# Attention as one pipeline over all units of all heads, with no copies of the operands

### What is the reference?

```python
def gqa_attend(q, k, v):                      # 8 query heads, 2 kv heads, d = 128
    b, lq, hq, d = q.shape
    qg = q.reshape(b, lq, ATT_KV_HEADS, hq // ATT_KV_HEADS, d)
    s = jnp.einsum('bqhgd,bkhd->bhgqk', qg, k).astype(F32) * (d ** -0.5)
    p = jax.nn.softmax(s, axis=-1).astype(v.dtype)
    return jnp.einsum('bhgqk,bkhd->bqhgd', p, v).reshape(b, lq, hq, d)

def finish(o, z):                             # 512 latent queries, 768 keys
    b, l = o.shape[:2]
    return (o.reshape(b, l, ATT_Q_DIM) * jax.nn.silu(z)) @ w_out

def one_block(qs):                            # differential attention, 4 heads, d = 64
    a1, a2 = qs
    s1 = jnp.einsum('bhqd,bhkd->bhqk', a1, k1_all).astype(F32_2) * scale
    s2 = jnp.einsum('bhqd,bhkd->bhqk', a2, k2_all).astype(F32_2) * scale
    p = jax.nn.softmax(s1, axis=-1) - lam * jax.nn.softmax(s2, axis=-1)
    return jnp.einsum('bhqk,bhkv->bqhv', p.astype(v_all.dtype), v_all)
```

### Which lines change?

`attend` no longer loops over heads. One software pipeline runs over all units (a unit is 128 queries of one head, with both maps where there are two): in step i TensorE makes the scores of unit i, the transposes of unit i-2 and the product with the values of unit i-3. The copies of queries, keys and values are gone and the matmuls read the originals. The product with the values is made for each unit, with 128 columns, into its quarter of a PSUM bank that alternates between heads, and the values stay the stationary operand. The transposed probabilities have two buffers of one unit. For two maps the scores of a unit are waited for and signalled together, and their matmuls alternate between the maps. ScalarE's order is: copy out unit i-2, then exponential of unit i. VectorE's is: maxima of unit i, division of unit i-1, and a finished head one step after its last product. The functions that call `attend` are unchanged. Removed lines of the function shown above are mostly left out.

```diff
@@ -1336,130 +1336,132 @@
     nc = k.nc
     QT, HALF = LAT // P, TOK // 2
-    units = QT * maps
+    heads = outer * inner
+    units = heads * QT
     with ExitStack() as c:
         sem = lambda n: c.enter_context(nc.semaphore(f"{name}_{n}"))
         sb = lambda n, s: c.enter_context(nc.sbuf_tensor(f"{name}_{n}", s, FP32))
-        qs, ks, vs = sb("qs", [P, LAT]), sb("ks", [P, TOK]), sb("vs", [P, NC6, P])
         prob = sb("prob", [P, 2, maps, TOK])
-        pt = sb("pt", [P, NC6, LAT])
...
+        pt = sb("pt", [P, 2, NC6, P])
+        mx, bias, total, recip, weight = (sb(n, [P, units * maps]) for n in ("mx", "bias", "total", "recip", "weight"))
+        scored, mx_ready, bias_ready, exp_ready, recip_ready, weight_ready, scaled, prob_ready = (
+            sem(n) for n in "scored mx bias exp recip weight scaled prob".split())
         turned, pt_ready, mixed, out_ready = (sem(n) for n in "turned pt mixed out".split())
         block = c.enter_context(nc.Block())
...
-                with eng.Fori(0, inner) as j:
...
+        def kv_of(j):
+            return (j // QT) // inner if shared_kv else j // QT
+        def bank_of(j, m):
+            return 2 * ((j * maps + m) % 2)
         @block.tensor
         def _(pe):
...
-                        pe.wait_ge(exp_ready, h * units + (u - 1))
...
+            def score(j):
+                h, qt = j // QT, j % QT
+                if j:
+                    pe.wait_ge(exp_ready, (j - 1) * maps + maps if maps == 2 else j - 1)
+                for b in range(2):
                     for m in range(maps):
...
-                pe.wait_ge(pt_ready, h * QT + QT)
...
+                        rows = slice(64 * m, 64 * m + 64) if maps == 2 else slice(0, P)
+                        last = nc.tensor.matmul(k.ps[:, bank_of(j, m) + b, 0:HALF], q[rows, h, qt * P:(qt + 1) * P],
+                                                kk[rows, kv_of(j), b * HALF:(b + 1) * HALF], start=True, stop=True)
+                last.then_inc(scored, 1)
+            def turn(j):
+                pe.wait_ge(prob_ready, j + 1)
+                if j:
+                    pe.wait_ge(pt_ready, j)
                 for ch in range(NC6):
-                    last = nc.tensor.matmul(k.ps[:, 6, :], vs[:, ch, :], pt[:, ch, :], start=(ch == 0), stop=(ch == NC6 - 1))
+                    last = nc.tensor.transpose(k.ps[:, 4 + ch // 3, (ch % 3) * P:(ch % 3 + 1) * P],
+                                               prob[:, j % 2, 0, ch * P:(ch + 1) * P], k.ident)
+                last.then_inc(turned, 1)
+            def mix(j):
+                h, qt = j // QT, j % QT
+                pe.wait_ge(pt_ready, j + 1)
+                if qt == 0 and h >= 2:
+                    pe.wait_ge(out_ready, h - 1)
+                for ch in range(NC6):
+                    last = nc.tensor.matmul(k.ps[:, 6 + h % 2, qt * P:(qt + 1) * P], vtok[:, kv_of(j), ch, :], pt[:, j % 2, ch, :],
+                                            start=(ch == 0), stop=(ch == NC6 - 1))
                 last.then_inc(mixed, 1)
...
+            for i in range(units + 3):
+                if i < units:
+                    score(i)
+                if 0 <= i - 2 < units:
+                    turn(i - 2)
+                if i - 3 >= 0:
+                    mix(i - 3)
         @block.scalar
         def _(act):
...
-                act.wait_ge(mixed, h)
-                nc.scalar.activation(qs[:, :], q[:, bass.ds(h, 1), :].rearrange("p a n -> p (a n)"), ACT.Copy)
-                nc.scalar.activation(ks[:, :], kk[:, bass.ds(kv, 1), :].rearrange("p a n -> p (a n)"), ACT.Copy)
...
-                nc.scalar.activation(vs[:, :, :], v, ACT.Copy).then_inc(fetched, 1)
...
+            def exponential(j):
+                for m in range(maps):
+                    u = j * maps + m
+                    act.wait_ge(bias_ready, u + 1)
+                    if j >= 2:
+                        act.wait_ge(turned, j - 1)
+                    nc.scalar.activation(prob[:, j % 2, m, :].rearrange("p (b n) -> p b n", b=2),
+                                         k.ps[:, bank_of(j, m):bank_of(j, m) + 2, 0:HALF], ACT.Exp,
+                                         bias=bias[:, u:u + 1], scale=scale, accum_out=total[:, u:u + 1]).then_inc(exp_ready, 1)
+            def take(j):
+                act.wait_ge(turned, j + 1)
+                if j >= 2:
+                    act.wait_ge(mixed, j - 1)
+                nc.scalar.activation(pt[:, j % 2, :, :].rearrange("p (b c) d -> p b c d", b=2),
+                                     k.ps[:, 4:6, 0:3 * P].rearrange("p b (c d) -> p b c d", c=3), ACT.Copy).then_inc(pt_ready, 1)
+            for i in range(units + 2):
+                if i - 2 >= 0:
+                    take(i - 2)
+                if i < units:
+                    exponential(i)
         @block.vector
         def _(dve):
...
+            def biases(j):
+                dve.wait_ge(scored, j + 1)
+                for m in range(maps):
+                    u = j * maps + m
+                    nc.vector.tensor_reduce(mx[:, u:u + 1], k.ps[:, bank_of(j, m):bank_of(j, m) + 2, 0:HALF],
+                                            mybir.AxisListType.XY, ALU.max).then_inc(mx_ready, 1)
+                    dve.wait_ge(mx_ready, u + 1)
                     nc.vector.tensor_scalar(bias[:, u:u + 1], mx[:, u:u + 1], -scale, None, ALU.mult).then_inc(bias_ready, 1)
...
+            def normalise(j):
+                for m in range(maps):
+                    u = j * maps + m
+                    dve.wait_ge(exp_ready, u + 1)
                     nc.vector.reciprocal(recip[:, u:u + 1], total[:, u:u + 1]).then_inc(recip_ready, 1)
...
+                    dve.wait_ge(recip_ready, u + 1)
                     if m:
                         nc.vector.tensor_scalar(weight[:, u:u + 1], recip[:, u:u + 1], weights, None, ALU.mult).then_inc(weight_ready, 1)
...
+                        dve.wait_ge(weight_ready, j + 1)
+                        dve.wait_ge(scaled, j + 1)
+                        nc.vector.scalar_tensor_tensor(prob[:, j % 2, 0, :], prob[:, j % 2, 1, :], weight[:, u:u + 1],
+                                                       prob[:, j % 2, 0, :], ALU.mult, ALU.add).then_inc(prob_ready, 1)
                     else:
...
+                        nc.vector.tensor_scalar(prob[:, j % 2, 0, :], prob[:, j % 2, 0, :], recip[:, u:u + 1], None,
                                                 ALU.mult).then_inc(scaled if maps == 2 else prob_ready, 1)
...
+            def finish(h):
+                dve.wait_ge(mixed, (h + 1) * QT)
                 if z is None:
...
+                    nc.vector.tensor_copy(out[:, h, :], k.ps[:, 6 + h % 2, :]).then_inc(out_ready, 1)
                 else:
...
+                    nc.vector.tensor_tensor(out[:, h, :], k.ps[:, 6 + h % 2, :], z[:, h, :], ALU.mult).then_inc(out_ready, 1)
+            for i in range(units + 4):
+                if i < units:
+                    biases(i)
+                if 0 <= i - 1 < units:
+                    normalise(i - 1)
+                if i >= 4 and (i - 3) % QT == 0:
+                    finish((i - 3) // QT - 1)
+            dve.wait_ge(out_ready, heads)
 def take_tile(k, engine, dst, func=None):
```

More of the change, by code:

```diff
@@ L1342, in attend @@
         sb = lambda n, s: c.enter_context(nc.sbuf_tensor(f"{name}_{n}", s, FP32))
-        qs, ks, vs = sb("qs", [P, LAT]), sb("ks", [P, TOK]), sb("vs", [P, NC6, P])
         prob = sb("prob", [P, 2, maps, TOK])
-        pt = sb("pt", [P, NC6, LAT])
-        mx, bias, total, recip, weight = (sb(n, [P, units]) for n in ("mx", "bias", "total", "recip", "weight"))
-        fetched, scored, mx_ready, bias_ready, exp_ready, recip_ready, weight_ready, scaled, prob_ready = (
-            sem(n) for n in "fetched scored mx bias exp recip weight scaled prob".split())
+        pt = sb("pt", [P, 2, NC6, P])
@@ L1349, in attend @@
+        mx, bias, total, recip, weight = (sb(n, [P, units * maps]) for n in ("mx", "bias", "total", "recip", "weight"))
+        scored, mx_ready, bias_ready, exp_ready, recip_ready, weight_ready, scaled, prob_ready = (
+            sem(n) for n in "scored mx bias exp recip weight scaled prob".split())
         turned, pt_ready, mixed, out_ready = (sem(n) for n in "turned pt mixed out".split())
         block = c.enter_context(nc.Block())
-        def each(eng, body):
-            for o in range(outer):
-                with eng.Fori(0, inner) as j:
-                    body(j + o * inner, o if shared_kv else j)
@@ L1357, in scores @@
-        def scores(par):
-            return k.ps[:, 2 * par:2 * par + 2, 0:HALF]
+        def kv_of(j):
+            return (j // QT) // inner if shared_kv else j // QT
+        def bank_of(j, m):
+            return 2 * ((j * maps + m) % 2)
         @block.tensor
         def _(pe):
[L1362 to L1368, removed]
-                        pe.wait_ge(exp_ready, h * units + (u - 1))
[L1370 to L1385, removed]
```

(36 more changed lines are left out.)

### What does the profiler show before the change?

One profiled execution on the slowest core, in us unless ns is written; L12 is line 12 of the kernel. 1 busy time (PEld: TensorE's weight loads), 2 busy tenths in 40 slices (PEclk: granted clock), 3 DMA queues, 4 the chain that ended last, 5 costly groups with the idle time before them and its releaser, 6 DMA issues. The chain is left out here.

```text
span 5985.6 us, 78619 instructions
## 1 busy us (share of the span) xinstructions
PE 4919.3 (82%) x32794; PEld 3276.0 (55%) x32794; DVE 1593.3 (27%) x3433; ACT 1095.8 (18%) x1827; POOL 195.3 (3%) x333
## 2 busy tenths in 40 slices
PE   6789999999869866758567679994468999999996
PEld 2456766666755423334443334332237888888885
DVE  0145555555540112220542310003820000000001
ACT  1223333333320123220101310001120000000001
POOL 0000101010100000000000000000000000000000
PEclk8799999999989986769668789997779999999998
DMA  9300000000001100001000012203018877877784
GB/s 412 143 28 19 24 25 24 25 24 17 30 27 52 42 32 0 25 26 42 0 25 22 18 46 70 95 31 151 14 36 318 315 302 282 326 305 302 288 323 163
DMA packets 85382, 666.27 MB, mean 111 GB/s; under 512 B 9392, under 2 KB 10544, under 8 KB 40496
## 3 DMA queue, kind: packets, MB, share of 16 engines
q1 hardware_dynamic: 79264, 641.68, 27.8%
q0 software_dynamic: 5904, 21.50, 0.9%
HBM read 630.38 MB, written 32.77 MB: 111 GB/s over the span
## 5 line engine op out<-in xcount | busy, mean ns | idle before, releaser
L2564 PEld LDWEIGHTS ps<-mr_xg,mr_up_ring 128*128 128x128 f32 x8448 | 965.9, 192 | 64.4 <-issue 63.8
L2564 PE MATMUL ps<-mr_xg,mr_up_ring 128*128 128x128 f32 x8448 | 966.7, 275 | 1.3 <-ACT mr_xg L2591 1.3
L613 PE MATMUL ps<-u,dn_ring 128*128 128x256 f32 (+1 forms) x1536 | 589.4, 514 | 46.4 <-ACT dn_eg L886 39.3
L2576 PE MATMUL ps<-mr_down_ring,mr_hidden 128*128 128x512 f32 x1056 | 477.0, 592 | 0.0
L2618 DVE TENSOR_TENSOR mr_hidden<-mr_act,ps 128x256 f32<-128x256 f32 x144 | 57.4, 399 | 1381.5 <-ACT mr_act L2599 1381.5
L613 PEld LDWEIGHTS ps<-u,dn_ring 128*128 128x128 f32 x1536 | 274.5, 194 | 186.4 <-issue 102.0
L2059 PE MATMUL ps<-arena,ffn_ring 128*128 128x512 f32 x704 | 307.0, 597 | 29.7 <-DVE hidden L2214 15.2
L2576 PEld LDWEIGHTS ps<-mr_down_ring,mr_hidden 128*128 128x128 f32 x1056 | 189.6, 191 | 183.6 <-issue 183.6
L2599 ACT ACTIVATE mr_act<-ps 128x256 f32<-128x256 f32 x144 | 52.8, 366 | 1280.6 <-PE ps L2564 1280.6
L721 PE MATMUL ps<-dn_y,dn_xx 64*64 64x64 f32 x3840 | 239.7, 223 | 38.5 <-ACT dn_y L956 37.2
L721 PEld LDWEIGHTS ps<-dn_y,dn_xx 64*64 64x64 f32 x3840 | 194.6, 137 | 91.8 <-ACT dn_y L956 90.5
(11 more groups left out here) (497 smaller groups left out, 5843.1 us busy)
## 6 DMA issues: line engine op xcount, KB each, us to landing
mr_up_ring<-moe_up SPq DMA_DIRECT2D x120, 2048.0 KB, 8.3
mr_down_ring<-moe_down SPq DMA_DIRECT2D x120, 1024.0 KB, 7.3
mod_ring<-mod_w SPq DMA_DIRECT2D x36, 2048.0 KB, 11.4
dn_ring<-dn_w SPq DMA_DIRECT2D x48, 512.0 KB, 3.4
mr_up_ring<-moe_up_narrow SPq DMA_DIRECT2D x24, 1024.0 KB, 4.8
ffn_ring<-ffn_up SPq DMA_DIRECT2D x22, 1024.0 KB, 4.8
mr_down_ring<-moe_down_narrow SPq DMA_DIRECT2D x24, 512.0 KB, 3.3
ffn_d_ring<-ffn_down SPq DMA_DIRECT2D x8, 1408.0 KB, 6.0
```

The costliest lines, as they stand in the source:

```text
L613: done = nc.tensor.matmul(k.ps[:, bank + b, 0:n], ring[:, i % RING, kt * P:(kt + 1) * P], u[:, kt, t0:t0 + n], start=(kt == 0), stop=(kt = ...
L2564: last = nc.tensor.matmul(k.ps[:, ch % 2, (m * width + f) * P:(m * width + f + 1) * P], up_ring[:, ch % UR, at * P:(at + 1) * P], xg[:, kt ...
L2576: last = nc.tensor.matmul(k.ps[:, 4 + half, :], hidden[:, ch % 2, f * P:(f + 1) * P], down_ring[:, ch % DR, f * D + half * BANK:f * D + (h ...
```

### How fast was the old version?

| | value |
|---|---|
| time, median of 3 runs | 5991.6 us (5986.97 to 5991.62) |
| time of the profiled execution | 5987.21 us |
| span of the profiled execution | 5985.6 us |
| TensorE matmul busy | 4919.3 us, 82% of the span |
| VectorE busy | 1593.3 us, 27% |
| ScalarE busy | 1095.8 us, 18% |
| mean granted TensorE clock | 0.891 |
| first attention stage | 2264.8 to 2512.0 us, 247.2 us |
| differential attention stage | about 3255 to 3406 us, 151.0 us |

### Faster or slower?

Faster: a run takes 3.3% less time than it did.

The changed kernel takes 5791.19 us (median of 4 runs, 5790.56 to 5796.96) against 5991.51 us before (4 runs); the ratio is 0.967, 95% interval 0.9653 to 0.9686. It is 200 us faster. The profiled execution of after took 5796.96 us, at a mean granted clock of 0.904 against 0.891.

A forecast was written before the change was run, and what follows sets the result against it. The prediction took the two attention stages to be bound by TensorE's waits at a low clock, not by engine work. Savings of 125 and 43 us made 168, taken as 162: 5830 us, range 5795 to 5880.

The forecast's parts named there:

- TensorE bounds the first stage, at 3.4 us a unit, 109 us in all: First attention stage: scores 1.3, transposes 0.7 and values product 1.4 us make 3.4 a unit, 109 us for 32 units.
- Filling, draining and a first stretch at low clock take the first stage from 109 to 122 us: First attention stage: pipeline ends and an initial low clock raise 109 us to about 122, for a saving of 125 us.
- Second stage, 5.5 to 6 us a unit, 92 us in all: Second attention stage: scores through second exponential 4.8 us, plus half a microsecond of copy; 5.5 to 6 a unit, about 92 us.
- The ends and a clock below full take the second stage from 92 to 108 us: Second attention stage: pipeline ends and reduced clock raise 92 us to about 108, for a saving of 43 us.
- The stages take 247.2 and 151.0 us before: Starting lengths of the two attention stages in the kernel before, taken as 247.2 and 151.0 us from the profile.
- I take 162, since the clock may stay partly low: Both attention stages: the summed saving of 168 us was lowered to 162 for a clock that may stay partly low.
- Twelve short records for the values product of a unit take 1.4 us at full clock: First attention stage, values product: 12 records of 128 columns at 0.114 us each, 1.4 us a unit.
- The copies and the break at each head are removed: Both attention stages: the copies and the drain per head go, with TensorE's wait for the division; no separate size given.
- It would be slower if every short product paid for its weight load in the open at half clock: Attention stages: TensorE at 11 and 12 us a unit, 352 and 192 us, kernel 6140 us; chance of slower 0.03.

### Why was the prediction wrong?

The prediction was 5830 us with a range of 5795 to 5880; the kernel took 5791.2 us. The direction, the bound of each stage and the mechanism held. Terms of the sum were mis-sized, all to the same side: the gain of 200 us was put at 162. Two kinds of term failed most: what a low clock and the ends of the pipeline would still cost (17 us too much), and the time from unit to unit in the second stage (5.75 us predicted, 5.03 measured, 11.5 us too much over 16 units).

The main cause of the measured outcome is the lag between a unit's scores and its transposes, across all heads. With the transposes brought back from two steps behind the scores to one (the product from three to two, and ScalarE's exponential ahead of its copy again), and no copies and no break between heads as in the changed kernel, the kernel took 5965.4 us: 174 of the 200 us were gone. The two stages took 381.3 us in that run and 203.8 in the changed kernel; with extra matmuls that held the clock at 0.99 they took 312.8. So of the lag's 177 us in the stages, 109 are TensorE's waits for the softmax of the unit and 68 the low clock that such waits bring. The longer lag was not run with the copies and the break left in, so what it is worth alone on the kernel before stays open.

Step by step:

- *TensorE bounds the first stage, at 3.4 us a unit, 109 us in all.* Right: it is busy 107.9 of 109.7 us, and a unit takes 3.29 us. 32 of them are 105.3 us, 3.7 less than predicted.
- *Filling, draining and a first stretch at low clock take the first stage from 109 to 122 us.* This step failed. All of that took 109.7 - 105.3 = 4.4 us and not 13, 8.6 less: TensorE was idle for only 1.8 us of the whole stage, and the clock was 0.92 in the first 22.6 us and 1.00 after it. Stage: 122 predicted, 109.7 measured.
- *Second stage, 5.5 to 6 us a unit, 92 us in all.* This step failed too, and it is the largest single miss. The chain was named rightly (scores, two maxima, two exponentials, next scores), but its length was not: 4.8 us from the scores to the end of the second exponential and half a microsecond for ScalarE's copy make 5.3, and what takes 5.3 to 5.5 or 6 had no row behind it. The copy costs less as well: it holds the first exponential up by 0.3 us, but the second has to wait for its own maximum anyway and ends only 0.1 us later. Measured are 5.03 us from unit to unit; 16 units make 80.5 us, 11.5 less than predicted.
- *The ends and a clock below full take the second stage from 92 to 108 us.* Nearly right: 94.2 - 80.5 = 13.7 us, where 16 were predicted. The clock is 0.79 in the first 24 us and 1.00 through the middle of the stage. Stage: 108 predicted, 94.2 measured.
- *The stages take 247.2 and 151.0 us before.* The windows cut off their ends; the last output of the second ended at 3409.17 us and not at 3406. From the copy of the transposed values to the last output they are 248.1 and 154.6 us, 4.5 us more to save.
- *"I take 162, since the clock may stay partly low."* A deduction of 6 us with no row behind it, and a double count: both stages had an allowance for the clock already.

Together: 162 + 6 + (3.7 + 8.6) + (11.5 + 2.3) + 4.5 = 198.6 us, which but for rounding is the 198.8 us measured in the two stages. The clock's part of the miss is the shrinking allowance: where TensorE's waits go, the same records get shorter too. The kernel before with matmuls put into its waits, order and copies unchanged, took 5922.5 us, 68 us less than without them, at a clock of 1.00 and 0.90 in its stages.

- *Twelve short records for the values product of a unit take 1.4 us at full clock* (0.114 us each). Right: 1.34 us, so 5.4 us for four units, where one product of 512 columns took 5.15. What the prediction did not count is their use: with the product once per head as before, and all else as changed, the kernel took 5835.4 us, 44 us more, 34 of them seen in the two stages. The short products fill TensorE's wait for the exponentials in the second stage, and without them the clock there fell from 0.93 to 0.77.
- *The copies and the break at each head are removed.* Right as waits: without the copies, with the heads written out and the rest as before, the two stages took 56 us less; the kernel took 5957.3 us, only 34 less, and in its profiled execution a later loop that nobody had changed stalled for 27.8 us. As work the copies are all but free: the changed kernel with all of them put back, double buffered, took 5794.1 us, 3 us more.
- *It would be slower if every short product paid for its weight load in the open at half clock.* That did not happen: in the changed kernel's first stage the 384 records kept TensorE busy for 47.9 us, 0.125 each, with no idle time ahead of them. The 11 and 12 us a unit of that estimate were given without their working.

On the clock, the Trainium skill, "TensorE: Matmul & The Clock Gate", Part 1, says that "the default state is throttled, and activity releases the throttle"; the runs agree: the granted clock of the first stage was 0.72 in the kernel before and 1.00 with matmuls put into its waits. The same page, Part 3, says that small matmuls in different tiles of the array can run concurrently. The trace agrees: in the changed kernel eight records of 64 rows took 1.56 us, where four of the same 384 columns on 128 rows took 1.46.

The parts of the gain don't add up as separate terms. Taking the copies out of the kernel before gained 56 us in its stages and undoing the lag in the changed kernel cost 177, together more than the 199 of the whole change. What one wait costs depends on the clock, and the clock on all the other waits.

### What carries over to other kernels?

Let each engine work on a different unit, far enough apart that the slowest chain of the others fits into TensorE's work on the units between, and run that order over all heads with no break. Price such a change at the clock of a stage where TensorE hardly waits, and allow for a low clock once, at the start of the stage. Split a long product over the steps if that fills a wait: here the shorter matmuls were the faster ones. A stage that nobody touched can take longer too, here by up to 96 us in one run, so look at those as well.

### What did the runs show of the hardware?

Behind the attention stages, where nobody changed the code, one run took 96 us longer than the changed kernel (2678 us against 2582). In this run, the one with the shorter lag and fillers, the experts' loop stalled TensorE 22 times for up to 4.4 us with nothing in the profile to wait for, 76.9 of the 96 us. The row of these stalls:

```profile
PE ps L2571 <- issue: 76.9, 22, 4.4
```

and the queue that carries instructions, in that run and then in the changed kernel:

```profile
q8 instruction: 271, 4.44, 0.3%
```

```profile
q8 instruction: 168, 2.75, 0.2%
```

That is 103 packets more, of about 16 KB each. The kernel before without copies fetched 239 packets and stalled the same loop 9 times, 27.8 us; the other six kernels fetched 161 to 168 and had no such stall. The arithmetic in the loop is the same in all of them; what differs is the code ahead of it. That the loop's place in the instruction stream decides whether part of it is fetched again in each round is argued from this, not shown: no run shifted the loop alone. The Trainium skill, "Runtime: NRT & Kernel Launch", section "Instruction fetch mechanics", says that instructions come in blocks of 16 KiB and that a taken branch to a block which isn't loaded waits for its fetch. The packets' size agrees with it. In six of the eight kernels the same loop came round with no stall in the trace.
